# Second-table rows 22 slots behind the first, and two of every 16 of them in the first expert layer on VectorE

## The diff under test

- The rows of the second table run 22 slots behind those of the first instead of 16, in both expert layers: for the gathers, the diagonal matrices and the products. Each layer has 22 slots of second-table rows alone at its end, and 22 of first-table rows alone at its start.
- In the first layer, rows 5 and 12 of each step of 16 (64 rows of 512) have neither a diagonal matrix nor a product on TensorE. VectorE reads the gathered row, multiplies it by its column of weights and adds it to `ytmp`, a running sum in SBUF; a semaphore `vd_read` counts these rows, and their buffers come free by it.
- At the end of a tile of the first layer VectorE adds the two PSUM banks to that sum, then multiplies by the gate (one more pass over 128x1024) and adds to the residual stream.
- The counts on `v_read` skip the rows of VectorE. The point from which the second layer's mixer may start beside the expert layer (`CTX_DONE`) is 6 slots later.

```diff
@@ -30,6 +30,8 @@
 NK = 128
 TOPK = 16
 RING = 8
+LAG = 22
+DVE_ROWS = (5, 12)
 NEG = -3.0e38
 WCH = 256
 ADA_C = 24
@@ -240,7 +242,7 @@
 
         u_land = [sem(f"u_landed{i}") for i in range(RING)]
         v_land = [sem(f"v_landed{i}") for i in range(RING)]
-        u_read, v_read = sem("u_read"), sem("v_read")
+        u_read, v_read, vd_read = sem("u_read"), sem("v_read"), sem("v_read_by_vector")
         sc_done, sc_read, idx_ready, top_ready = sem("keyscores_done"), sem("keyscores_read"), sem("idx_ready"), sem("top_ready")
         exp_done, gelu_done, w_ready, diag_done, y_free = (sem("exp_done"), sem("gelu_done"), sem("w_ready"),
                                                           sem("diag_done"), sem("y_free"))
@@ -1061,6 +1063,20 @@
             t, h = STEPS[l][n]
             return qTs[l, t // 2][:, 2 * h + side, (t % 2) * P:(t % 2 + 1) * P]
 
+        ROWS0 = NT * HEADS * TOPK
+
+        def on_dve(m):
+
+            return m < ROWS0 and m % TOPK in DVE_ROWS
+
+        def dve_rows(m):
+
+            m = min(m, ROWS0)
+            return len(DVE_ROWS) * (m // TOPK) + sum(k < m % TOPK for k in DVE_ROWS)
+
+        def pe_rows(m):
+            return m - dve_rows(m)
+
         def pe_keyscores(l, n):
             g = BASE[l] + n
             b = scbank
@@ -1082,21 +1098,23 @@
                 g = BASE[l] + n
                 m = g * TOPK + k
                 ring, land, read = ((uring, u_land, u_read), (vring, v_land, v_read))[which]
-                if m >= RING:
-                    nc.gpsimd.wait_ge(read, m - RING + 1)
+                if m >= RING and which and on_dve(m - RING):
+                    nc.gpsimd.wait_ge(vd_read, dve_rows(m - RING + 1))
+                elif m >= RING:
+                    nc.gpsimd.wait_ge(read, pe_rows(m - RING + 1) if which else m - RING + 1)
                 if n == 0 and k < RING and k % 2 == 0:
                     nc.gpsimd.wait_ge(*ring_clear(l, which, k // 2))
                 nc.gpsimd.indirect_dma_start(ring[:, m % RING, :], None, tab(l, which),
                                              bass.IndirectOffsetOnAxis(idx[:, g % 4, k:k + 1], 0)).then_inc(land[m % RING], 16)
 
-            for n in range(steps + 1):
+            for slot in range(steps * TOPK + LAG):
+                n, k = divmod(slot, TOPK)
                 if n < steps:
-                    nc.gpsimd.wait_ge(idx_ready, BASE[l] + n + 1)
-                for k in range(TOPK):
-                    if n < steps:
-                        gather(n, k, 0)
-                    if n:
-                        gather(n - 1, k, 1)
+                    if k == 0:
+                        nc.gpsimd.wait_ge(idx_ready, BASE[l] + n + 1)
+                    gather(n, k, 0)
+                if slot >= LAG:
+                    gather(*divmod(slot - LAG, TOPK), 1)
 
         def dve_route(dv, l, n):
 
@@ -1157,7 +1175,7 @@
             yield
             dv.need(picked)
             if g >= 4:
-                nc.vector.wait_ge(v_read, (g - 3) * TOPK)
+                nc.vector.wait_ge(v_read, pe_rows((g - 3) * TOPK))
             nc.vector.scalar_tensor_tensor(out=idx[:, g % 4, :], in0=sel[:, 0:16], scalar=float(NK), in1=sel[:, 16:32],
                                            op0=ALU.mult, op1=ALU.add).then_inc(idx_ready, 1)
 
@@ -1177,16 +1195,39 @@
 
                 t = STEPS[l][i * HEADS][0]
                 s = 0 if t < CTX_TILES else 1
-                nc.vector.wait_ge(v_read, (BASE[l] + (i + 1) * HEADS) * TOPK)
+                nc.vector.wait_ge(v_read, pe_rows((BASE[l] + (i + 1) * HEADS) * TOPK))
                 nc.vector.wait_ge(*gate2_ld[l, s])
                 yb = ybank[(TILE0[l] + i) % len(ybank)]
                 for half in range(2):
                     cc = slice(half * 512, (half + 1) * 512)
-                    ins = nc.vector.tensor_tensor(ytmp[:, cc], yb[half][:, :], gate2s[l, s][:, cc], ALU.mult)
+                    if l == 0:
+                        nc.vector.wait_ge(vd_read, dve_rows((i + 1) * HEADS * TOPK))
+                        ins = nc.vector.tensor_tensor(ytmp[:, cc], yb[half][:, :], ytmp[:, cc], ALU.add)
+                    else:
+                        ins = nc.vector.tensor_tensor(ytmp[:, cc], yb[half][:, :], gate2s[l, s][:, cc], ALU.mult)
                 ins.then_inc(y_free, 1)
                 nc.vector.wait_ge(y_free, TILE0[l] + 2 * l + i + 1)
+                if l == 0:
+                    dv(nc.vector.tensor_tensor(ytmp, ytmp, gate2s[l, s], ALU.mult))
                 ins = nc.vector.tensor_tensor(R[:, t, :], R[:, t, :], ytmp, ALU.add)
                 r_ready.give(ins) if t in (CTX_TILES - 1, NT - 1) else dv(ins)
+
+            def row(slot):
+
+                m = slot - LAG
+                if l or m < 0 or not on_dve(m):
+                    return
+                g, k_ = divmod(m, TOPK)
+                nc.vector.wait_ge(v_land[m % RING], 16 * (m // RING + 1))
+                nc.vector.wait_ge(w_ready, g + 1)
+                w = w16[:, g % 2, k_:k_ + 1]
+                if g % HEADS == 0 and k_ == DVE_ROWS[0]:
+                    ins = nc.vector.tensor_scalar(ytmp, vring[:, m % RING, :], w, None, ALU.mult)
+                else:
+                    nc.vector.wait_ge(vd_read, dve_rows(m))
+                    ins = nc.vector.scalar_tensor_tensor(out=ytmp, in0=vring[:, m % RING, :], scalar=w, in1=ytmp,
+                                                         op0=ALU.mult, op1=ALU.add)
+                ins.then_inc(vd_read, 1)
 
             for n in range(2):
                 for _ in dve_route(dv, l, n):
@@ -1203,8 +1244,9 @@
                                                    accum_out=act16[:, g % 2, k_:k_ + 1]).then_inc(u_read, 1)
                     if k_ == 0 and n:
                         weights(n - 1)
-                    if k_ == 1 and n > HEADS and n % HEADS == 1:
+                    if k_ == LAG - TOPK and n > HEADS and n % HEADS == 1:
                         residual(n // HEADS - 1)
+                    row(n * TOPK + k_)
                     if k_ >= 2:
                         next(ahead, None)
                     if k_ == TOPK - 1:
@@ -1212,7 +1254,8 @@
                             pass
                     yield
             weights(steps - 1)
-            for k_ in range(TOPK):
+            for k_ in range(LAG):
+                row(steps * TOPK + k_)
                 yield
             residual(steps // HEADS - 1)
             nc.vector.wait_ge(r_ready.sem, r_ready.made)
@@ -1230,49 +1273,48 @@
             def diagonal(n, k_):
                 g = BASE[l] + n
                 m = g * TOPK + k_
+                if on_dve(m):
+                    return
                 if k_ == 0:
                     nc.scalar.wait_ge(w_ready, g + 1)
                 if m >= DIAG:
-                    nc.scalar.wait_ge(v_read, m - DIAG + 1)
+                    nc.scalar.wait_ge(v_read, pe_rows(m - DIAG + 1))
                 nc.scalar.activation(diag[:, m % DIAG, :], ident, ACT.Copy, scale=w16[:, g % 2, k_:k_ + 1]).then_inc(diag_done, 1)
 
             softmax(0)
             softmax(1)
-            for n in range(steps + 1):
+            for slot in range(steps * TOPK + LAG):
+                n, k_ = divmod(slot, TOPK)
                 g = BASE[l] + n
-                for k_ in range(TOPK):
-                    if n:
-                        diagonal(n - 1, k_)
-                    if k_ == 1 and 1 <= n and n + 1 < steps:
-                        softmax(n + 1)
-                    if k_ < TOPK - 1:
-                        yield
-                if n < steps:
+                if slot >= LAG:
+                    diagonal(*divmod(slot - LAG, TOPK))
+                if k_ == LAG - TOPK + 1 and 1 <= n and n + 1 < steps:
+                    softmax(n + 1)
+                if k_ == TOPK - 1 and n < steps:
                     nc.scalar.wait_ge(u_read, (g + 1) * TOPK)
                     nc.scalar.activation(gel16[:, g % 2, :], act16[:, g % 2, :], ACT.Gelu).then_inc(gelu_done, 1)
                 yield
 
         def pe_peer(l):
             steps = len(STEPS[l])
-            for n in range(steps + 1):
-                for k_ in range(TOPK):
-                    if k_ == 1 and n + 2 < steps:
-                        pe_keyscores(l, n + 2)
-                    if n:
-                        g = BASE[l] + n - 1
-                        m = g * TOPK + k_
-                        i, h = (n - 1) // HEADS, (n - 1) % HEADS
-                        yb = ybank[(TILE0[l] + i) % len(ybank)]
-                        if h == 0 and k_ == 0 and i >= len(ybank):
-                            nc.tensor.wait_ge(y_free, TILE0[l] + 2 * l + i + 1 - len(ybank))
-                        nc.tensor.wait_ge(v_land[m % RING], 16 * (m // RING + 1))
-                        nc.tensor.wait_ge(diag_done, m + 1)
-                        for half in range(2):
-                            last = nc.tensor.matmul(yb[half][:, :], diag[:, m % DIAG, :],
```

(27 more changed lines are left out.)

## What the kernel has to compute

```python
def _peer(h, wq, k1, k2, u_tab, v_tab):
    def blk(tb):                                   # 128 tokens
        qh = (tb @ wq).reshape(PEER_BLOCK, PEER_HEADS, 2, PEER_DKEY)
        s1 = jnp.einsum('thd,kd->thk', qh[:, :, 0], k1)
        s2 = jnp.einsum('thd,kd->thk', qh[:, :, 1], k2)
        v1, i1 = lax.top_k(s1, PEER_TOPK)
        v2, i2 = lax.top_k(s2, PEER_TOPK)
        ...
        sc, j = lax.top_k(cand, PEER_TOPK)
        e = jnp.take_along_axis(cidx, j, axis=-1)
        gate = jax.nn.softmax(sc, axis=-1)
        act = jax.nn.gelu(jnp.einsum('thkd,td->thk', u_tab[e], tb), approximate=False)
        return jnp.einsum('thk,thkd->td', gate * act, v_tab[e])

# in each layer, after the mixer:
x = x + mx[5] * _peer(...)
ctx = ctx + mc[5] * _peer(...)      # not in the last layer
```

## The kernel as it stood

| | before |
|---|---|
| time, median of 3 runs | 3209.52 us (3209.27 to 3215.7) |
| the profiled execution | 3218.27 us, its span 3216.4 us |
| TensorE matmul busy | 2659.2 us (83%) |
| VectorE busy | 1963.3 us (61%) |
| ScalarE busy | 735.7 us (23%) |
| GpSimd busy | 1768.6 us (55%) |
| gathers of both tables (software DMA queue) | 809.16 MB, 66.4% of 16 DMA engines' span |
| chain that ended last, by engine | PE 49%, POOL 17%, DVE 14%, issue 9%, DMA 7%, ACT 4% |

### Its profile

The page is one execution under the profiler, slowest core; times in us unless marked ns, Lnnn a source line. Parts: engine busy times, 40 slices in busy tenths (PEclk is TensorE's granted clock), DMA queues, the critical chain, the costliest instruction groups (busy, mean ns, idle before and its releaser), DMA issues.

```text
span 3216.4 us, 29763 instructions
## 1 busy us (share of the span) xinstructions
PE 2659.2 (83%) x9660; PEld 1506.0 (47%) x9660; DVE 1963.3 (61%) x4719; ACT 735.7 (23%) x1759; POOL 1768.6 (55%) x1631
## 2 busy tenths in 40 slices
PE   8888887899799999899888888976768677777777
PEld 5557453355455433355445444756556422222223
DVE  1335556877565565567888873555854566666653
ACT  2221213233121211233322122321221122221221
POOL 1003657777677675667756564003210577777775
PEclk9999999999899999899999998987888899999999
DMA  7335999999999999999988886310012799999998
GB/s 302 130 138 196 357 340 329 356 358 355 383 381 407 408 410 412 404 338 359 340 291 291 286 290 265 118 40 1 1 71 93 247 391 408 405 406 376 407 405 332
DMA packets 244822, 951.05 MB, mean 296 GB/s; under 512 B 28544, under 2 KB 28992, under 8 KB 228672
## 3 DMA queue, kind: packets, MB, share of 16 engines
q0 software_dynamic: 223472, 809.16, 66.4%
q1 hardware_dynamic: 21200, 140.01, 11.4%
HBM read 947.91 MB, written 1.15 MB: 295 GB/s over the span
## 4 chain that ended last, share of the span: by engine, by line
PE 49%; POOL 17%; DVE 14%; issue 9%; DMA 7%; ACT 4%; SPq 0%; DVEq 0%; ACTq 0%; POOLq 0%
PE bank L1271 21%; POOL big L1089 17%; DMA big<-in_peer_v_dram,big 6%; PE bank L966 5%; PE bank L1488 4%; PE bank L384 4%; PE bank L511 3%; DVE big L1201 2%; PE bank L898 2%; ACT big L1237 1%; PE bank L2115 1%; PE bank L1727 1%; DVE big L1816 1%; PE bank L1740 1%; PE bank L1963 1%
## 5 line engine op out<-in xcount | busy, mean ns | idle before, releaser
L1271 PE MATMUL bank<-big 128*128 128x512 f32 x3072 | 1471.0, 616 | 332.8 <-ACT big L1237 170.7
L1201 DVE SCALAR_TENSOR_TENSOR big<-big 128x1024 f32<-128x1024 f32 x768 | 935.5, 1222 | 445.1 <-DMA big<-in_peer_u_dram,big 436.4
L1089 POOL DMA_INDIRECT big<-in_peer_u_dram,big x768 | 839.9, 1094 | 513.9 <-issue 223.8
L1271 PEld LDWEIGHTS bank<-big 128*128 128x128 f32 x3072 | 554.0, 193 | 1098.8 <-issue 682.1
L1089 POOL DMA_INDIRECT big<-in_peer_v_dram,big x768 | 842.5, 1097 | 399.4 <-PE bank L1271 208.6
L1237 ACT ACTIVATE big<-fix,big 128x128 f32<-128x128 f32 x768 | 265.8, 394 | 435.6 <-PE bank L1271 356.6
L1914 POOL TENSOR_TENSOR big<-big 128x512 f32<-128x512 f32 x20 | 31.4, 1571 | 297.4 <-ACT big L1772 251.0
L384 PE MATMUL bank<-big,cs 128*2 128x256 f32 x768 | 178.4, 387 | 17.1 <-DMA big<-in_wstream_dram 12.2
L966 PE MATMUL bank<-big 128*128 128x256 f32 x768 | 173.0, 385 | 1.8 <-ACT big L2156 1.1
L966 PEld LDWEIGHTS bank<-big 128*128 128x128 f32 x768 | 148.0, 194 | 29.6 <-issue 10.2
L1488 PE MATMUL bank<-big 128*128 128x256 f32 x640 | 148.0, 386 | 5.8 <-ACT big L1563 5.8
(11 more groups left out here) (330 smaller groups left out, 2801.8 us busy)
## 6 DMA issues: line engine op xcount, KB each, us to landing
big<-in_wstream_dram SPq DMA_DIRECT2D x124, 1024.0 KB, 8.0
big<-in_peer_u_dram,big POOLq DMA_INDIRECT x768, 6.6
big<-in_peer_v_dram,big POOLq DMA_INDIRECT x768, 6.6
big<-mods_scratch POOLq DMA_DIRECT2D x7, 512.0 KB, 5.1
big<-mods_scratch SPq DMA_DIRECT2D x5, 512.0 KB, 16.5
big<-in_c_dn_dram SPq DMA_DIRECT2D x1, 1216.0 KB, 12.2
R<-in_ctx_in_dram SPq DMA_DIRECT2D x1, 1024.0 KB, 9.5
R<-in_x_dram SPq DMA_DIRECT2D x1, 1024.0 KB, 7.8
```

The lines of the kernel that those rows point to most:

```text
L1089: nc.gpsimd.indirect_dma_start(ring[:, m % RING, :], None, tab(l, which), bass.IndirectOffsetOnAxis(idx[:, g % 4, k:k + 1], 0)).then_inc(l ...
L1201: nc.vector.scalar_tensor_tensor(out=uring[:, m % RING, :], in0=uring[:, m % RING, :], scalar=1.0, in1=hts[t // 2 if l == 0 else 0][:, t % ...
L1271: last = nc.tensor.matmul(yb[half][:, :], diag[:, m % DIAG, :], vring[:, m % RING, half * 512:(half + 1) * 512], start=(h == 0 and k_ == 0 ...
```

## Measured

Change in run time: -0.43%.

| | before | after |
|---|---|---|
| median of 20 runs each | 3215.97 us | 3202.50 us |
| ratio after / before, 95% interval | | 0.9957 [0.9943, 0.9971] |
| the profiled span | 3216.4 us | 3200.4 us |

The change makes the kernel 0.43% faster, about 14 us; single runs of the kernel before spread from 3204.53 to 3241.33 us, so the ratio is what counts. The forecast was 49 us. The direction was right, the size more than three times too large; the time lies inside the forecast range of 3110 to 3208 us, near its upper end.

What follows compares the result with a forecast made beforehand. No single engine bounds the first expert layer throughout: TensorE, transfers, or VectorE with TensorE, by stretch; transfers hold the second. Gains 26 + 13 + 15 - 5 = 49 us give about 3160 us, between 3110 and 3208 in 8 of 10.

Steps and rivals of the forecast that it cites:

- TensorE leads some 320 us and each slot there shrinks by 8%, worth 26 us: First expert layer, stretches such as 720:800 and 1440:1520 us: TensorE sets the pace, slots shrink about 8%, gaining 26 us.
- The last 480 us gain 15 us: Last 480 us of the first expert layer: shorter waits for diagonal matrices, net of VectorE's extra work, gain 15 us.
- What the relief of TensorE is worth: First expert layer: each second-table row costs TensorE 1.92 us, so the 64 moved rows take 123 us off it.
- The stretch led by the transfers gains nothing: First expert layer, 480 us including 1120:1200: transfers set the pace at 409 GB/s, so the gain is nothing.
- The start of the layer, 13 us: First 320 us of the first expert layer: about 4% shorter, gaining 13 us.
- The distance of 22 slots: Both expert layers: weights get six slots more, helping the last 480 us; second layer's lone rows cost about 5 us.
- The rival: Late stretches and start: VectorE sets the pace, most of its 78 us is paid, about 3250 us; slower by over 0.2%: 0.12.

## Afterwards

### Why the forecast had the right sign and the wrong size

**The main cause.** TensorE did not set the pace by itself in most of the first expert layer, so the 123 us of products taken off it were worth only about 32 us, and VectorE's work on them late in the layer took about 18 us of that back. With the 64 of 512 row products off TensorE and nothing put on VectorE in their place the kernel was 1.0% faster (ratio 0.9901, against 1.0006 with the distance of 22 slots alone). Putting those products on VectorE took 0.56 percentage points back, and what is left is the measured gain: 0.43%, 14 us. The price that can be measured is paid late in the layer. With VectorE's products cut to one column of 1024 for the last 24 rows of the 64 (all but one of them, waits kept) the ratio was 0.9897; with the same cut for the first 40 (all but three) it was 0.9967, not to be told from the full change at 0.9957.

**TensorE leads some 320 us and each slot there shrinks by 8%, worth 26 us: wrong for most of them.** This step failed: 6.6 us were found. It read the pace from the highest busy share. Slots are counted here by the dot products with first-table rows, one a slot, 512 in the layer. In slots 96 to 160 TensorE was 95% busy (171.4 of 181 us), yet with its rows moved the stretch took 181 us again, with VectorE's share left out as well 181 us, and with half the bytes for the second table besides, at 271 GB/s instead of 357, still 178 us. GpSimd sets the pace there: a gather of 128 rows holds it for about 1.15 us, and 0.305 us pass before the next. In the profile before, its gathers waited for TensorE only 2.1 us in the whole stretch. The idle time that "issue" ends is part of the cost of a gather, so an engine shown as 79% busy was full. Of the 8% forecast, 5.7% were found in slots 352 to 384, where GpSimd's gathers had waited for TensorE for 17.1 us: 111.5 to 105.1 us, 6.4 us. This one holds over all eight traces: 111.0 and 111.5 us with all rows on TensorE, 104.9 to 105.7 without the 64. The forecast also took 1440 to 1520 us for a stretch without weights beside the gathers; three loads of 1 MB were issued there, 3.15 of its 27.8 MB.

**The last 480 us gain 15 us: wrong.** This is the second step that failed. Slots 384 to 511 took 427.3 us before and 427.3 after. The distance alone did shorten them, to 415.0 us, and with the rows off TensorE besides and on neither engine they took 406.3; VectorE's products then cost 21 us. The forecast saw VectorE as the risk, busy for 366.5 of 427 us, but netted its extra work against a shorter wait for the diagonal matrices. That wait did shrink, from 38.5 to 22.6 us. But TensorE and VectorE pass the woven mixer back and forth there: TensorE's waits for VectorE were 25.8 us before, 33.4 with the rows on neither engine, and 42.4 with them on VectorE, which had 20.8 us more to do than before. So about 9 us of the 21 are longer waits, and about 11 are matmuls that took longer, as told next. With VectorE's late products cut to one column the stretch took 410 us.

**What the relief of TensorE is worth: overstated by its clock too.** Between the first dot product and the last row product of the first layer TensorE was busy 1497.8 us before and 1421.8 after, 76 us less where 123 went; with VectorE's products left out it was 92 less. In slots 384 to 511 it ran nearly the same number of matmul records with VectorE's late products whole and cut to one column, 1392 and 1393, and took 348.4 us for them at a granted clock of 0.90 and 337.4 at 0.94 (means over both levels, 1.2 and 2.4 GHz). A TensorE that idled more, 80 of 428 us against 73 of 410, was given the lower level more often, and its work grew by 11 us. The Trainium skill, "TensorE: Matmul & The Clock Gate", Part 1, says that the clock follows how busy the engine has been; the trace agrees. The forecast's sum had taken 1.92 us a row off and left all other matmuls as they were. How much of the time of the kernel hangs on this clock was not tried by itself, and outside slots 384 to 511 its share in the missing 47 us is not shown.

**The stretch led by the transfers gains nothing: nearly right.** Slots 160 to 352 went from 632.6 to 624.4 us, at 400 GB/s instead of 395. The distance alone, with all rows on TensorE, gave 623.4 in its trace, so these 8 us are not shown to come from the moved rows. With the moved rows on neither engine the stretch took 620.8 us, and with a quarter fewer bytes in that layer besides 596.2, so the transfers do hold it. They do not hold it alone: from 1120 to 1200 us in the kernel before, where the forecast read the transfers as the limit at 409 GB/s, GpSimd was busy for 62.3 us and the gaps ahead of its gathers took the other 18, with 1.6 us of them a wait for TensorE.

**The start of the layer, 13 us: half of it.** Slots 0 to 96 went from 315.1 to 307.9 us. With VectorE's products left out they took 303.9, so these cost at most some 4 us here.

**The distance of 22 slots.** On its own it gave a ratio of 1.0006 [0.9978, 1.0034], and the moved rows at the old distance gave 0.9956 [0.9938, 0.9975], the whole gain. The forecast counted 15 us for it together with the late stretch, and 5 us lost at the second layer's ends. With the distance alone slots 384 to 511 lost 12.3 us, but the six more slots after the last dot product of the first layer cost 10.2 (41.5 us instead of 31.3), which the forecast had put at nothing for this layer; in the full change they cost 6.7. In the second layer, the traces of eight kernels that differ there in nothing but the distance, six at 22 slots and two at 16, gave 696.1 to 711.6 us and 700.3 and 710.0 us, so that a loss of 5 us can be neither confirmed nor ruled out. Its end is plain: the last product ends 41.1 us after the last dot product at 22 slots, and 30.8 and 31.3 us at 16. The forecast had this layer held by the transfers at 406 GB/s. GpSimd was full there too, with 122.5 us busy and 37.8 us of gaps ended by "issue" in 160 us, and no run tells which of the two holds it.

**The rival.** A slower kernel, at about 3250 us, by VectorE's 78 us paid in the late stretches and at the start: the late stretches were the right place, the size was not. About 18 us were paid, and none that could be measured at the start.

### What to carry to other kernels

Before moving work off the busiest engine, ask of each stretch who stands second. GpSimd, where it only issues gathers, is full when its busy time and the gaps that "issue" ends add up to the stretch, though its busy share may be 79%. Move the work only in stretches where the receiving engine is idle for other reasons: here the first 40 of VectorE's 64 products cost nothing that could be measured, and the last 24 took back more than half of what the relief was worth. Two engines that hand work back and forth can both be slowed by either one, even at about 85% busy. Rows that run farther behind shorten the time to the last dot product and lengthen the time after it, so both have to be counted.

### What the runs showed of the hardware

- A gather of 128 rows took GpSimd about the same time for rows of 2 KB as of 4 KB: over slots 96 to 160, 1083 ns and 1254 ns on average for the second table, 1203 and 1062 for the first, 1.45 and 1.46 us from one gather to the next for both tables together. The Trainium skill, "Perfetto Trace Analysis", in its section on GpSimd's DMA instructions, says that the profiled time of such an instruction is that of making its descriptors and not of moving the data; this agrees.
- Between two gathers GpSimd never left less than 303 ns, in any of the eight traces, and nine in ten of the gaps were of 303 to 315 ns. The shortest gather took 932 ns.
- Gathers lasted longer on average beside a busy VectorE. In the trace before, of 1536 gathers the 277 that VectorE overlapped for under a fifth of their time lasted 937 ns on average, and the 546 that it overlapped for 99% of it or more 1238 ns. The Trainium skill, "SBUF — State Buffer", section "Who interferes with whom", says that a VectorE instruction with two SBUF inputs contends with a GpSimd instruction that reads SBUF; the averages point the same way, but overlap alone does not do it: from 2560 to 3000 us, 138 gathers that a dot product with two SBUF inputs overlapped for about three quarters lasted 937 ns as well. No run isolated it, and moving 78 us of work to VectorE did not lengthen GpSimd's busy time over the span (1768.6 us before, 1756.4 after).
